# A norm's last squares summed on VectorE instead of in TensorE's accumulation

## The edit

VectorE adds the last tile's square (and that of the last but one at the attention's end) to `sumsq`, half by half. The statistic of a half is then a single product over `sumsq`, except for the second half of the last norm (st == LAST), which stays at two. The first half's statistic is issued behind k-tile 5 of the second half's products instead of behind k-tile 3. The second half's add stands in `norm_vector` after tile 5.

```diff
+        LAST = 6
...
         def ss_before(st):
-            return 9 * (st - 1) - 2 * (st > PAIR)
+            return 11 * (st - 1)
...
+        def add_last_half(dve, st, hf):
+
+            steps = 9 + hf if st != PAIR else 7 + 2 * hf
+            at = half[hf]
+
+            def add(square):
+                dve.wait_ge(ss_step, ss_before(st) + steps)
+                nc.vector.tensor_tensor(sumsq[:, at], sumsq[:, at], square, ALU.add).then_inc(ss_step, 1)
+
+            if st == PAIR:
+                dve.wait_ge(sq_ready, ONE + x_before(st) + 7 + 2 * hf)
+                add(c_row[:, at])
+                steps += 1
+            dve.wait_ge(sq_ready, ONE + x_before(st) + last_half(st, hf))
+            add(tmp[:, 0, at])
+
         def stat_tensor(pe, st, hf):
-            pe.wait_ge(ss_step, ss_before(st + 1))
             if hf == 1:
                 pe.wait_ge(rs_step, rs_before(st) + 1)
-            nc.tensor.matmul(bank[6][:, half[hf]], ones[:, :], sumsq[:, half[hf]], start=True, stop=False)
-            pe.wait_ge(sq_ready, ONE + x_before(st) + last_half(st, hf))
-            if st == PAIR:
-                nc.tensor.matmul(bank[6][:, half[hf]], ones[:, :], c_row[:, half[hf]], start=False, stop=False)
-            nc.tensor.matmul(bank[6][:, half[hf]], ones[:, :], tmp[:, 0, half[hf]], start=False,
+            if st == LAST and hf == 1:
+                nc.tensor.matmul(bank[6][:, half[1]], ones[:, :], sumsq[:, half[1]], start=True, stop=False)
+                pe.wait_ge(sq_ready, ONE + x_before(st) + last_half(st, 1))
+                nc.tensor.matmul(bank[6][:, half[1]], ones[:, :], tmp[:, 0, half[1]], start=False,
+                                 stop=True).then_inc(stat_done, 1)
+                return
+            pe.wait_ge(ss_step, ss_before(st + 1) - (0 if hf else (2 if st == PAIR else 1)))
+            nc.tensor.matmul(bank[6][:, half[hf]], ones[:, :], sumsq[:, half[hf]], start=True,
                              stop=True).then_inc(stat_done, 1)
...
                     update_half(dve, bank[7], gate, 1)
+                if j == 5:
+                    add_last_half(dve, st, 1)
...
                     update_half(dve, bank[5], gate(j), 0)
+                    add_last_half(dve, st, 0)
...
-                           lambda f: pe.wait_ge(a_lo_ready, ONE + FT * k + f + 1), st, 3)
+                           lambda f: pe.wait_ge(a_lo_ready, ONE + FT * k + f + 1), st, 5)
...
-            last_tile_tensor(pe, S_OUT + 2 * (DT - 1), 2, (bank[1], bank[7]), y_hi, y_lo, 16, 2, 3)
+            last_tile_tensor(pe, S_OUT + 2 * (DT - 1), 2, (bank[1], bank[7]), y_hi, y_lo, 16, 2, 5)
...
                     update_half(dve, bank[1], mod[:, M_GMA, j:j + 1], 0)
+                    add_last_half(dve, 2, 0)
...
-                        if hf == 1 and j == DT - 2 and k == 3:
+                        if hf == 1 and j == DT - 2 and k == 5:
                             stat_tensor(pe, PAIR, 0)
...
             update_half(dve, bank[5], mod[:, M_GMB, DT - 1:DT], 0)
+            add_last_half(dve, PAIR, 0)
```

## What the kernel has to compute

```python
def rmsnorm(x, w):
    xf = x.astype(jnp.float32)
    y = xf * lax.rsqrt(jnp.mean(xf * xf, axis=-1, keepdims=True) + EPS)
    return (y * w.astype(jnp.float32)).astype(x.dtype)
...
    for i in range(DEPTH):
        ...
        h = modulate(rmsnorm(x, ffn_norm_w[i, 0]), sh1, sc1)
        x = x + FFN_HALF * g1[:, None, :] * swiglu(h, ffn_w_gu[i, 0], ffn_w_down[i, 0])
        h = modulate(rmsnorm(x, mix_norm_w[i]), shm, scm)
        # y: Mamba-2 mixer in layer 0, windowed attention (shared K/V) in layer 1
        x = x + gm[:, None, :] * y
        h = modulate(rmsnorm(x, ffn_norm_w[i, 1]), sh2, sc2)
        x = x + FFN_HALF * g2[:, None, :] * swiglu(h, ffn_w_gu[i, 1], ffn_w_down[i, 1])
    return rmsnorm(x, final_norm_w)
```

## Baseline

| | |
|---|---|
| median of 3 runs | 2087.6 us (2087.15 to 2088.01) |
| span of the profiled execution | 2086.5 us |
| TensorE busy | 2070.2 us (99%) |
| VectorE busy | 1162.2 us (56%) |
| ScalarE busy | 839.9 us (40%) |
| granted TensorE clock | 9 tenths or more in all 40 slices |
| products with ones for `sumsq` (L364), `c_row` (L367), `tmp` (L368) | 24, 4 and 24 instructions, two to a product |
| full-width add to `sumsq` (L358) | 685 ns |
| longest pieces of the chain that ended last | 17.21 us (DMA at the start), 8.82 us (DMA), and 4.04, 4.04 and 4.03 us at 383.40, 1177.04 and 1563.35 us |

### One profiled run, no edit

How to read it: one execution, slowest core, us unless ns; L and a number is a source line. 1 busy time by engine, 2 the same in 40 slices (tenths; PEclk the granted TensorE clock), 3 DMA queues, 4 the chain that set the end, 5 groups by cost and what they waited for, 6 DMA issues and landing times.

```text
span 2086.5 us, 28043 instructions
## 1 busy us (share of the span) xinstructions
PE 2070.2 (99%) x10606; PEld 1726.6 (83%) x10606; DVE 1162.2 (56%) x1811; ACT 839.9 (40%) x1307; POOL 5.1 (0%) x34
## 2 busy tenths in 40 slices
PE   9999999999999999999999999999999999999998
PEld 6888888987788888888888988888888788888887
DVE  6555566687877754555566653333237964333333
ACT  4233222467667744332222442223226854222222
POOL 0000000000000000000000000000000000000000
PEclk9999999999999999999999999999999999999999
DMA  8555576354444323455567532233332123332322
GB/s 334 184 188 201 201 246 231 129 139 132 117 134 133 108 80 112 153 190 201 198 225 259 168 100 87 95 101 106 96 111 61 52 65 97 101 101 93 109 91 71
DMA packets 83075, 291.90 MB, mean 140 GB/s; under 512 B 8880, under 2 KB 11824, under 8 KB 82352
## 3 DMA queue, kind: packets, MB, share of 16 engines
q1 hardware_dynamic: 82704, 290.62, 42.1%
q10 hardware_dynamic: 288, 0.13, 0.0%
HBM read 288.49 MB, written 2.23 MB: 139 GB/s over the span
## 4 chain that ended last, share of the span: by engine, by line
PE 92%; DVE 3%; ACT 2%; issue 1%; DMA 1%; SPq 0%; ACTq 0%; DVEq 0%
PE bank L239 29%; PE bank L240 29%; PE bank L241 29%; DVE tmp L404 1%; DMA raw<-w_stream 1%; PE bank L861 1%; PE bank L1519 1%; DVE w_lo_sb L234 1%; PE bank L1554 1%; PE bank L1534 1%; PE bank L870 1%; DVE h_lo L397 1%; ACT w_hi_sb L229 1%; PE bank L865 0%; DMA sums<-sums_rows 0%
## 5 line engine op out<-in xcount | busy, mean ns | idle before, releaser
L239 PE MATMUL bank<-h_hi,w_hi_sb 128*128 128x512 f32 (+1 forms) x1984 | 754.5, 380 | 3.2 <-DVE h_lo L468 1.2
L241 PE MATMUL bank<-h_hi,w_lo_sb 128*128 128x512 f32 (+1 forms) x1984 | 745.2, 376 | 0.0
L240 PE MATMUL bank<-h_lo,w_hi_sb 128*128 128x512 f32 (+1 forms) x1984 | 745.0, 376 | 0.0
L234 DVE TENSOR_TENSOR w_lo_sb<-raw,w_hi_sb 128x1024 fp32r<-128x1024 f32 x356 | 421.7, 1198 | 105.8 <-ACT w_hi_sb L229 101.7
L239 PEld LDWEIGHTS bank<-h_hi,w_hi_sb 128*128 128x128 f32 x1984 | 373.5, 188 | 76.9 <-issue 5.9
L241 PEld LDWEIGHTS bank<-h_hi,w_lo_sb 128*128 128x128 f32 x1984 | 373.3, 188 | 68.3
L240 PEld LDWEIGHTS bank<-h_lo,w_hi_sb 128*128 128x128 f32 x1984 | 373.6, 188 | 65.6 <-issue 0.2
L229 ACT ACTIVATE w_hi_sb<-raw 128x1024 fp32r<-128x1024 f32 x356 | 354.0, 1028 | 69.3 <-PE bank L241 66.0
L783 DVE TENSOR_TENSOR tmp<-tmp,bank 128x512 f32<-128x512 f32 x88 | 60.5, 688 | 413.5 <-ACT tmp L743 209.1
L239 PE MATMUL bank<-a_hi,w_hi_sb 128*128 128x512 f32 (+1 forms) x792 | 290.1, 366 | 0.0
L241 PE MATMUL bank<-a_hi,w_lo_sb 128*128 128x512 f32 (+1 forms) x792 | 289.4, 365 | 0.0
(11 more groups left out here) (229 smaller groups left out, 1651.7 us busy)
## 6 DMA issues: line engine op xcount, KB each, us to landing
raw<-w_stream SPq DMA_DIRECT2D x356, 512.0 KB, 4.1
mod_raw<-w_mod SPq DMA_DIRECT2D x144, 512.0 KB, 4.7
sums<-sums_rows SPq DMA_DIRECT2D x7, 1024.0 KB, 8.8
decays<-decay_rows SPq DMA_DIRECT2D x8, 768.0 KB, 4.1
first_mod<-w_mod SPq DMA_DIRECT2D x10, 512.0 KB, 15.4
first_mod<-w_first SPq DMA_DIRECT2D x3, 1024.0 KB, 19.0
x_trunk<-x_in SPq DMA_DIRECT2D x2, 1024.0 KB, 6.1
trunk_out<-x_trunk SPq DMA_DIRECT2D x2, 512.0 KB, 2.8
```

The source lines that it names most:

```text
L234: nc.vector.tensor_tensor(w_lo_sb[:, s, 0:width], raw[:, s, 0:width], w_hi_sb[:, s, 0:width], ALU.subtract).then_inc(w_lo, 1)
L239: nc.tensor.matmul(ps, s_hi, m_hi, start=start, stop=False)
L240: nc.tensor.matmul(ps, s_hi, m_lo, start=False, stop=False)
L241: return nc.tensor.matmul(ps, s_lo, m_hi, start=False, stop=stop)
```

## Timing with the edit

About level: a run takes 0.15% more time than it did.

The kernel after takes 2090.96 us (median of 21 runs, 2090.06 to 2091.42), the kernel before 2088.01 us in 21 runs beside it: +2.95 us, ratio 1.0015 with a 95% interval of 1.0009 to 1.0021. Thirteen products fewer, and the kernel is a little slower. The profiled executions say the same: span 2089.7 us against 2086.5 us.

What follows compares the result with a forecast made beforehand. The prediction took the chain through statistic, rstd and VectorE's normalisation to bound the turns: 4 x 0.68 + 0.63 - 0.43 = +2.9 us, lowered to +2.6 us for VectorE idle, giving 2090.2 us, range 2087.4 to 2092.2.

Steps and rivals of the forecast that it cites:

- twelve of the thirteen products lie where TensorE isn't the limit: At the turns between sublayers: dropping these products was not expected to count towards the 5.6 us of all 13.
- the first half's statistic comes 0.72 - 0.43 = 0.29 us later: First half at a turn: issue two k-steps later costs 0.72 us, less one product dropped, so +0.29 us.
- the second half's add between tiles 5 and 6 costs 0.39 us: VectorE between normalised tiles 5 and 6: a half-width operation adds 0.39 us to the chain.
- the terms: Chain changes summed over the turns: 4 x 0.68 + 0.63 - 0.43 = +2.9 us.
- the discount: Some idle on VectorE may take up a few tenths, so the forecast was +2.6 us instead of +2.9 us.
- Turn 5: Two products go (-0.15 us) and two adds come (+0.78 us) at this turn: +0.63 us.
- at the end the dropped product gives its whole 0.43 us back: At the end nothing stands behind the product dropped in the first half: -0.43 us.
- The strongest way to the other side: TensorE sets the pace at the turns, full 5.6 us come off: 2082.0 us; faster by over 0.2% got 0.05.

## Looking back

### Why the prediction was right

**The main cause, shown.** A turn is here the stretch from the first half's update of x's last tile to VectorE's first normalised tile of the second half; at the sixth, the end, it runs to the second half's update. The change makes the kernel 2.95 us slower (2088.01 to 2090.96 us) because at the five turns between sublayers the pace is set by a chain through the statistic, rstd and VectorE's normalisation, not by TensorE, and the change lengthens this chain. Its two parts, measured one at a time: the second half's add on VectorE, placed between normalised tiles, lengthens the turns by 2.19 us in all (that part alone: 2090.46 us beside 2087.97 us); the first half's part, with its later product, by 0.69 us in all (alone: 2088.85 us). Together 2.88 us; the whole change lengthens the turns by 2.89 us.

**That twelve of the thirteen products lie where TensorE isn't the limit: right.** This holds most plainly for the six in the statistics of the second halves. With these left out and nothing put in their place the kernel took 2088.15 us beside 2087.97 us. TensorE's wait for the low parts of the weights grew from 1.2 to 3.6 us instead, and no turn changed by more than 0.02 us. The six in the first halves of the five turns do count, but as a link of the chain and not as time of TensorE: the statistic issued later made a turn 0.72 us longer with all products kept and 0.28 us longer with one product dropped, in turns 1 to 4. The busy share is an average; before TensorE takes over at a turn it has up to 0.5 us of waiting already, and products left out in front of that only lengthen it. The Trainium skill (Perfetto Trace Analysis, Identifying the Most-Contended Engine) warns that TensorE's matmul busy share is no good measure of how close it is to its roofline, the most it could do. This case fits that: 99% busy before, 99% after, with 13 products fewer and 3 us more.

**That the first half's statistic comes 0.72 - 0.43 = 0.29 us later, two k-tiles less one product: right, measured 0.28 us** in each of turns 1 to 4 of the kernel with that part alone. With only the issue moved behind k-tile 5 and all products kept, each of turns 1 to 5 grew by 0.71 to 0.74 us and the kernel took 2091.75 us: the 0.72 us of six products of 0.12 us, undiminished. And the kernel after with the product issued behind k-tile 3 again took 2089.79 us beside 2088.02 us, so the later issue makes up about 1.2 us of the loss. What fills the rest of the wait is serial work on ScalarE, here of the kernel after at the first turn (start us, us, instruction):

```profile
383.41 0.42 ACT L343 ACTIVATE tmp<-x_trunk 128x256 f32<-128x256 f32 x1 [5.33 <-DVE x_trunk L556]
385.48 0.47 ACT L394 ACTIVATE rstd<-bank,eps 128x256 f32<-128x256 f32 x1 [1.65 <-PE bank L387]
385.97 1.28 ACT L396 ACT_TABLE_LOAD   x1
387.26 0.42 ACT L396 ACTIVATE rstd<-rstd 128x256 f32<-128x256 f32 x1
```

ScalarE stands idle for 1.65 us in front of the logarithm, waiting for the product: whatever moves the product moves everything behind it. The table load stands between logarithm and exponential. The Trainium skill (ScalarE: Activation LUTs, What ACT_TABLE_LOAD costs) gives about 1283 ns for such a load, and the trace agrees (1.28 us). The same section adds a drain of about 1380 ns, which these rows don't show: the exponential starts 1.29 us after the load's start, and that is what the wait holds here.

**That the second half's add between tiles 5 and 6 costs 0.39 us: right in kind, 0.06 us too large.** I had taken the time of a half-width update of x for it. The add holds VectorE for 0.33 us (394.50 to 394.83 us in the kernel after):

```profile
394.10 0.48 DVE L416 SCALAR_TENSOR_TENSOR h_lo<-tmp,mod,h_hi 128x256 fp32r<-128x256 f32 x1
394.50 0.42 DVE L368 TENSOR_TENSOR sumsq<-sumsq,tmp 128x256 f32<-128x256 f32 x1
394.83 0.48 DVE L423 SCALAR_TENSOR_TENSOR tmp<-x_trunk,scale_col,rstd 128x256 f32<-128x256 f32 x1
```

VectorE has no gap before or after it, so all 0.33 us go into the chain. The few tenths that I took off the sum for idle time of VectorE had no row behind them, and they aren't there: the terms gave +2.9 us, the discount made +2.6 us of it, and the turns measure +2.89 us. That the sum before the discount fits so closely is partly luck. Turns 1 to 4 came out 0.26 us shorter in all than their terms, nearly all of it the cheaper add, and turn 5 came out 0.23 us longer.

**Turn 5, forecast at -0.15 us for the statistic with two products fewer and +0.78 us for two adds, together +0.63 us: the adds right in kind, the gain not there.** It came to +0.86 us. The earlier statistic brought nothing: the first normalised tile lies 5.01 us behind the update, 5.02 us before. There ScalarE is making the high parts of two weight slabs, and the logarithm follows them without a gap (kernel after):

```profile
1708.43 1.99 ACT L229 ACTIVATE w_hi_sb<-raw 128x1024 fp32r<-128x1024 f32 x2
1710.32 0.46 ACT L394 ACTIVATE rstd<-bank,eps 128x256 f32<-128x256 f32 x1
```

A statistic that is ready sooner waits for ScalarE. The kernel after with the statistic issued behind k-tile 3 again bears this out: at this turn its product starts 1.45 us behind the update instead of 1.96 us, and the first normalised tile still lies 5.01 us behind it. The two adds cost 0.87 us, since the second reads the first one's result and starts 0.53 us after it, not 0.33 us (0.53 + 0.34 = 0.87 us):

```profile
1718.01 0.42 DVE L368 TENSOR_TENSOR sumsq<-sumsq,c_row 128x256 f32<-128x256 f32 x1
1718.54 0.43 DVE L368 TENSOR_TENSOR sumsq<-sumsq,tmp 128x256 f32<-128x256 f32 x1
1718.88 0.48 DVE L423 SCALAR_TENSOR_TENSOR tmp<-x_trunk,scale_col,rstd 128x256 f32<-128x256 f32 x1
```

**That at the end the dropped product gives its whole 0.43 us back: right.** From the first half's update to the second's it takes 8.34 us, 8.77 us before. It is the one place where nothing but TensorE's work stands between the dropped product and the end of the second half's products, and the one where dropping it shortens the kernel.

**The strongest way to the other side (TensorE sets the pace, 5.6 us come off): ruled out** by the two kernels named above, the one with the issue moved alone (3.8 us slower with the same products) and the one with products left out (no faster).

**What stays open.** Each kernel was profiled once, and stretches between the turns differ by up to a microsecond from one profile to another. The kernel with the second half's part alone reaches the first turn 0.70 us sooner than the kernel before and takes 1.01 us longer from there to the second turn (414.71 for 413.70 us). These 0.31 us are the size of the difference between its 2.49 us in all and its 2.19 us in the turns. The longer stretch lies in the mixer, where TensorE waits for VectorE's tile `el`; the kernel before has no such row of its products, the kernel after one of 0.3 us:

```profile
PE bank L885 <- DVE el L1335: 1.1, 2, 0.8
```

Whether the change causes this wait or it comes and goes between executions isn't shown, and neither is what moves the first turn. Nor was the second half's add tried at another place on VectorE, behind the low parts of slabs 2 and 3, where it would not stand in front of them.

### What to carry to other kernels

On a kernel that is 99% busy on one engine, find out at each place whether work taken off that engine shortens anything: if it waits even a few tenths of a microsecond for another engine soon afterwards, look there first, for here the saving ended there. Moving a sum from the engine with slack to the engine on the chain was a loss here even though it was the cheaper form of the sum (0.33 us for an add, 0.43 us for a product), and the point at which a small product is issued can cost more than the product itself: here 0.72 us for the two k-tiles, 0.43 us for the product. Add up such small terms turn by turn, from one fixed event to another, since the drift elsewhere is as large as they are.

### What the runs showed of the hardware that I had not expected

- A half-width add that depends on the add before it started 0.53 us after that one (1718.01 to 1718.54 us), while the operation behind an add that doesn't wait for it started after 0.33 to 0.34 us. The second add waits on a semaphore for the first; dependence and wait together cost 0.2 us on VectorE itself. The pair measured 0.52 us (1716.87 to 1717.39 us) with the second half's part alone and 0.53 us (1716.10 to 1716.63 us) with the statistic issued early again.
- A statistic product that follows the other products without a pause covers 0.59 us in its two instructions; behind a pause of 0.21 us it covered 0.70 us. The starts say the same: the second instruction began 0.21 us behind the first without the pause (384.85 to 385.06 us, kernel after) and 0.32 us behind it (384.14 to 384.46 us, statistic issued early again). So a wait that looks 0.2 us long cost 0.3 us.
